# Two probability buffers used in turn, and an earlier place in VectorE's program for the key rotation and the values' low halves

### What is the reference?

```python
hn = rms_norm(h, norm_gain)
q, k, v, g_attn, u_pool, g_pool = split(hn @ w_in)        # 1024, 128, 128, 1024, 1024, 1024 columns
a = swa_sink_attention(rope(q), rope(k), v, sinks)        # 16 heads of 64, 2 key/value heads,
                                                          # chunks of 64; keys: own and previous chunk, 16 meta, a sink
p = multiscale_pool(u_pool)                               # trailing means over 2, 4, 8, 16, then a product per group
h = h + concat[a * silu(g_attn), p * silu(g_pool)] @ w_out
out = rms_norm(h, final_norm_gain)[16:]
```

### Which lines change?

`prob` becomes two tiles. Chunks 0 and 2 use `prob_a`, chunks 1 and 3 `prob_b`; `prob_a` lies where the query tokens were and where the mixed activations are written later. The exponentials of chunk c wait for the transposes of chunk c-2. In VectorE's program the rotation of the keys moves from after the split of unit step RSTD_AT+3 to before the split of step RSTD_AT+2, and the values' low halves move from step RSTD_AT+4 to the end of step RSTD_AT+2. No operation is added or left out.

```diff
+        prob_a = sb("prob_a", [P, PAIRS, KEYS], where=region)
...
-        prob = sb("prob", [P, PAIRS, KEYS])
+        prob_b = sb("prob_b", [P, PAIRS, KEYS])
...
+        def prob(c):
+            return (prob_a, prob_b)[c % 2]
...
-                if c > 0:
-
-                    act.wait_ge(p_tp, KVH * c)
+                if c > 1:
+
+                    act.wait_ge(p_tp, KVH * (c - 1))
                 for j in range(PAIRS):
-                    nc.scalar.activation(prob[:, j, :], ps[:, 2 + j // 3, KEYS * (j % 3):KEYS * (j % 3 + 1)], ACT.Exp,
+                    nc.scalar.activation(prob(c)[:, j, :], ps[:, 2 + j // 3, KEYS * (j % 3):KEYS * (j % 3 + 1)], ACT.Exp,
...
                 if n == RSTD_AT + 1:
                     mean_squares()
+                if n == RSTD_AT + 2:
+                    rotate_keys()
                 for m in SPLITS_AT[n]:
                     split(m)
+                if n == RSTD_AT + 2:
+                    values_low()
                 for g in range(2):
                     if n == ROTATE_AT[g]:
                         rotate_queries(g)
                 if n == RSTD_AT + 3:
                     queries_low(0)
-                    rotate_keys()
-                if n == RSTD_AT + 4:
-                    values_low()
```

More of the change, by code:

```diff
@@ L230, in build @@
         region.close()
+        region = ExitStack()
+        prob_a = sb("prob_a", [P, PAIRS, KEYS], where=region)
+        region.close()
         mix_h = sb("mix_h", [P, KT, TOK], F32R)
@@ L481, in divide @@
                     nc.gpsimd.tensor_tensor(
-                        prob[:, js, :], prob[:, js, :],
+                        prob(c)[:, js, :], prob(c)[:, js, :],
                         stat[:, c % 2, 5, js].unsqueeze(2).broadcast_to([P, PPK, KEYS]), ALU.mult).then_inc(p_norm, 1)
@@ L1245, in probs @@
                 for j in range(PPK):
-                    tp(ps[:, 5, ts(j, P)], prob[:, PPK * v + j, 0:BAND], ident[:])
+                    tp(ps[:, 5, ts(j, P)], prob(c)[:, PPK * v + j, 0:BAND], ident[:])
                 for j in range(PPK):
-                    last = tp(ps[0:META, 6, ts(j, P)], prob[:, PPK * v + j, BAND:KEYS], ident[:])
+                    last = tp(ps[0:META, 6, ts(j, P)], prob(c)[:, PPK * v + j, BAND:KEYS], ident[:])
                 last.then_inc(p_tp, 1)
```

### What does the profiler show before the change?

One profiled execution on the slowest core, in us unless ns is written; L12 is line 12 of the kernel. 1 busy time (PEld: TensorE's weight loads), 2 busy tenths in 40 slices (PEclk: granted clock), 3 DMA queues, 4 the chain that ended last, 5 costly groups with the idle time before them and its releaser, 6 DMA issues.

```text
span 338.3 us, 5129 instructions; the slowest of 8 cores (335.5 to 338.3 us)
## 1 busy us (share of the span) xinstructions
PE 324.8 (96%) x1969; PEld 287.8 (85%) x1969; DVE 236.5 (70%) x333; ACT 186.0 (55%) x337; POOL 60.4 (18%) x59
## 2 busy tenths in 40 slices
PE   8889999999999999999999999999999999999990
PEld 6578889888889899999999989888888888888790
DVE  2578976849998796388785869996974565564612
ACT  4578965392744761735856465765444553444322
POOL 0000757600000020041184502000000030030300
PEclk9999999999999999999999999999999999999997
DMA  6999895016588675055454433766767785856033
GB/s 153 269 312 339 289 325 205 2 65 183 146 236 253 201 227 183 9 181 176 137 186 126 175 99 134 209 196 194 241 201 222 213 233 192 229 141 223 27 124 124
DMA packets 20056, 62.42 MB, mean 185 GB/s; under 512 B 2752, under 2 KB 3520, under 8 KB 19904
## 3 DMA queue, kind: packets, MB, share of 16 engines
q1 hardware_dynamic: 19888, 62.10, 59.4%
q10 hardware_dynamic: 144, 0.01, 0.0%
HBM read 60.00 MB, written 2.10 MB: 184 GB/s over the span
## 4 chain that ended last, share of the span: by engine, by line
PE 29%; DMA 15%; DVE 14%; issue 8%; ACT 8%; ACTq 0%; POOLq 0%; POOL 0%; DVEq 0%
DMA raw<-in_weights 15%; PE ps L1146 9%; DVE wl L768 6%; PE ps L1147 4%; PE ps L1065 4%; PE ps L1067 4%; PE ps L1066 4%; ACT wh L510 3%; ACT xw_h L510 2%; DVE xw_l L768 2%; PE ps L1235 1%; PE ps L1234 1%; DVE gate L877 1%; ACT prob L632 1%; PE ps L1248 1%
## 5 line engine op out<-in xcount | busy, mean ns | idle before, releaser
L768 DVE TENSOR_TENSOR wl<-raw,wh 128x1024 fp32r<-128x1024 f32 x71 | 92.8, 1314 | 46.0 <-ACT wh L510 45.9
L510 ACT ACTIVATE wh<-raw 128x1024 fp32r<-128x1024 f32 (+1 forms) x77 | 78.0, 1026 | 46.6 <-DMA raw<-in_weights 35.7
L1146 PE MATMUL ps<-act,wh 128*128 128x512 f32 x256 | 90.7, 398 | 0.3 <-DVE mixed L880 0.3
L1147 PE MATMUL ps<-act,wl 128*128 128x256 f32 x256 | 71.7, 280 | 0.0
L1146 PEld LDWEIGHTS ps<-act,wh 128*128 128x128 f32 x256 | 48.1, 188 | 11.6 <-issue 0.5
L1147 PEld LDWEIGHTS ps<-act,wl 128*128 128x128 f32 x256 | 48.4, 189 | 0.0
L1065 PE MATMUL ps<-act,wl 128*128 128x258 f32 (+3 forms) x128 | 36.8, 287 | 0.0
L1066 PE MATMUL ps<-act,wh 128*128 128x258 f32 (+3 forms) x128 | 36.2, 283 | 0.0
L1067 PE MATMUL ps<-act,wh 128*128 128x258 f32 (+3 forms) x128 | 36.1, 282 | 0.0
L768 DVE TENSOR_TENSOR xw_l<-raw,xw_h 128x1024 fp32r<-128x1024 f32 x16 | 19.6, 1226 | 17.3 <-ACT xw_h L510 17.3
L510 ACT ACTIVATE xw_h<-raw 128x1024 fp32r<-128x1024 f32 x16 | 17.0, 1060 | 20.2 <-DMA raw<-in_weights 20.2
(11 more groups left out here) (163 smaller groups left out, 651.4 us busy)
## 6 DMA issues: line engine op xcount, KB each, us to landing
raw<-in_weights SPq DMA_DIRECT2D x87, 512.0 KB, 4.6
h<-in_weights SPq DMA_DIRECT2D x11, 512.0 KB, 11.5
h<-in_x_own SPq DMA_DIRECT2D x4, 512.0 KB, 6.3
out<-h SPq DMA_DIRECT2D x8, 256.0 KB, 3.2
raw<-in_weights SPq DMA_DIRECT2D x6, 256.0 KB, 6.0
xt<-in_x_t SPq DMA_DIRECT2D x6, 256.0 KB, 13.4
halo_t<-in_x_halo_t SPq DMA_DIRECT2D x4, 256.0 KB, 13.1
fg<-in_fgain SPq DMA_DIRECT2D x1, 1024.0 KB, 8.7
```

The lines of the kernel that those rows point to most:

```text
L510: return nc.scalar.activation(dst, src, ACT.Copy, scale=scale)
L768: tt(split_slot(n, wl, xw_l), raw_buf(n), split_slot(n, wh, xw_h).bitcast(F32), ALU.subtract).then_inc(w_low, 1)
L1146: mm(ps[:, bank, :], w_h, act[:, k, :, HALO:COLS], start=k == 0, stop=False)
L1147: return mm(ps[:, bank, 0:TOK], w_l, act_h[:, k, HALO:COLS], start=False, stop=k == KT - 1)
```

### What were the times without the change?

| what | before |
|---|---|
| time, median of 2 runs (lowest to highest) | 348.7 us (340.16 to 357.24) |
| profiled execution | 341.25 us, span of its slowest core 338.3 us, all cores 335.5 to 338.3 us |
| TensorE matmul (PE), busy | 324.8 us, 96% of the span |
| VectorE (DVE), busy | 236.5 us, 70% |
| ScalarE (ACT), busy | 186.0 us, 55% |
| GpSimd (POOL), busy | 60.4 us, 18% |
| granted TensorE clock, the eight cores | 0.991 to 0.995 of full speed |

### Did it help?

The edit hardly moved the run time (-0.42%).

| | before | after |
|---|---|---|
| median time | 340.57 us (23 runs) | 338.97 us (24 runs) |
| ratio | | 0.9958, 95% interval 0.9947 to 0.997 |
| profiled execution, span of its slowest core | 338.3 us | 336.5 us |
| matmuls busy, core 0 | 324.8 us, 96% | 323.7 us, 97% |

The change made the kernel about 1.4 us faster (0.0042 of 340.57; by the interval 1.0 to 1.8 us). Eight of the 23 runs of before and two of the 24 of after took 356 us and more, one of them among the two first times of before, whose median was therefore 348.7; the ratio leaves these runs out, and without them the medians are 340.25 and 338.88 us.

A forecast was written before the change was run, and what follows sets the result against it. The prediction took TensorE to bound the kernel where the change acts. From 341.25 us profiled it took off 0.5 us and 0.3 us, with a little more for unlisted late starts: 340.0 us, range 336.5 to 346.0 us.

The forecast's parts named there:

- TensorE bounds the kernel: Where the change acts: TensorE's matmuls are nearly always busy, so VectorE or ScalarE changes return only moments TensorE stands still.
- the earlier rotation and low halves clear VectorE ahead of the first gate tile: First gate tile: VectorE is free before evacuating it, which removes TensorE's wait of 0.3 us.
- both terms: TensorE's wait for the attended values at L954, 0.5 us, and for the first gate tile's evacuation, 0.3 us.
- a little more: Extra gain, given no size, where the backlog comes back in matmuls that start late without being listed.
- The slower case: VectorE, waiting for ScalarE's keys and values, stalls the weight ring up to 8.0 us: about 349 us; over 2% slower, 0.04.

### Why was the prediction right, and where its sum was short?

**That TensorE bounds the kernel, and only its own standstills can come back, was right.** Between the first query transposes and the first output matmul the kernel took 160.09 us before and 158.56 after, as the mean of the cores; the difference of 1.53 us agrees with the gain of the timed runs (ratio 0.9958, 1.4 us of 340.57). ScalarE's exponentials had stood 8.3 us for the transposes of the chunk before; of that, and of what it held up behind it, TensorE felt less than an eighth.

**The main cause is ScalarE's wait for the single probability buffer, which cost TensorE about 0.92 us between the second product of probabilities and values and the third.** That stretch took 11.34 us before, 10.42 us with the change, 10.43 us with the second buffer alone, and 11.34 us again with both tiles present and the old wait put back. Another 0.08 us follows in the next stretch (12.34 and 12.26 us). How 8 us became 0.9 us can be followed in core 1 of the kernel before. VectorE's and then TensorE's lines (start, us, instruction, idle time before it):

```profile
140.25 2.36 DVE L768 TENSOR_TENSOR wl<-raw,wh 128x1024 fp32r<-128x1024 f32 x2 [7.97 <-ACT wh L510]
...
149.36 1.23 DVE L768 TENSOR_TENSOR wl<-raw,wh 128x1024 fp32r<-128x1024 f32 x1 [1.44 <-ACT wh L510]
...
153.69 0.68 DVE L930 TENSOR_TENSOR pm<-ps,pm 16x512 fp32r<-16x512 f32 x1 [0.96 <-ACT pm L510]
...
155.00 0.68 DVE L954 SCALAR_TENSOR_TENSOR mixed<-ps,mixed 128x512 f32<-128x512 f32 x1
```

```profile
145.31 0.28 PE L1268 MATMUL ps<-pm,vm 96*128 96x256 f32 x1
145.61 0.66 PE L1246 MATMUL ps<-ident,prob 128*128 128x128 f32 x4
...
155.01 0.28 PE L1067 MATMUL ps<-act,wh 128*128 128x264 f32 x1
155.82 0.35 PE L1065 MATMUL ps<-p_h,v_l 128*128 128x256 f32 x1 [0.53 <-DVE mixed L954]
156.01 0.28 PE L1066 MATMUL ps<-p_h,v_h 128*128 128x256 f32 x1
```

While ScalarE stood at the exponentials, VectorE got no high half for 7.97 us. It then worked off the backlog until 155.68 us with 2.4 us of idle time, and its evacuation of the first chunk's attended values (L954), which frees the bank, came after TensorE was there: 0.69 us lost. TensorE had lived on weights made ahead meanwhile. The other 0.23 us of the 0.92 went earlier, behind the second product: the transposes of the next probabilities (L1246) began 0.30 us after the start of the product's last matmul, where it is 0.12 in the kernel after, and the second of them came 0.06 us later than it does there. They need the probabilities that GpSimd has divided. VectorE, still at its backlog, let that division start at 144.41 us only, and its first half ended at 145.56; TensorE's weight load shows the wait:

```profile
145.61 0.42 PEld L1246 LDWEIGHTS ps<-ident,prob 128*128 128x128 f32 x4 [0.23 <-POOL prob L481]
```

In core 1 of the kernel after, the evacuation ended 4.6 us before TensorE came to the product (147.63 + 0.68 = 148.31, and 152.88):

```profile
147.63 0.68 DVE L960 SCALAR_TENSOR_TENSOR mixed<-ps,mixed 128x512 f32<-128x512 f32 x1
```

```profile
152.88 0.28 PE L1072 MATMUL ps<-p_h,v_l 128*128 128x256 f32 x1
```

The two ends of this are shown by the runs with the buffer alone and with the old wait; the steps between are read from the trace.

**That the earlier rotation and low halves clear VectorE ahead of the first gate tile was right.** From the key transposes to the gate matmul behind them TensorE took 1.18 us before and 0.57 after; with these moves alone 0.57, with the buffer alone 1.22. In core 1 of the kernel before, VectorE made the values' low halves and a weight's low half (L845 and L768) right ahead of the gate tile's evacuation, which ended at 85.28 + 0.42 = 85.70 us, after TensorE's key transposes (84.72 + 0.82 = 85.54 us); in core 1 of the kernel after it ended at 80.49 + 0.43 = 80.92 us, 2.7 us before TensorE's next gate matmul. VectorE and TensorE before, then the same two after:

```profile
82.33 0.42 DVE L845 TENSOR_TENSOR v_l<-v_raw,v_h 128x256 fp32r<-128x256 f32 x1
...
83.42 1.23 DVE L768 TENSOR_TENSOR wl<-raw,wh 128x1024 fp32r<-128x1024 f32 x1
84.57 0.68 DVE L877 TENSOR_REDUCE mixed<-ps 128x256 f32<-128x512 f32 x1
85.28 0.42 DVE L880 TENSOR_TENSOR mixed<-mixed,rstd_row 128x256 f32<-128x256 f32 x1
```

```profile
84.72 0.82 PE L1218 MATMUL ps<-ident,k_twice 128*128 128x128 f32 x6
85.85 0.47 PE L1146 MATMUL ps<-act,wh 128*128 128x512 f32 x1 [0.32 <-DVE mixed L880]
```

```profile
80.49 0.43 DVE L886 TENSOR_TENSOR mixed<-mixed,rstd_row 128x256 f32<-128x256 f32 x1
```

```profile
83.09 0.82 PE L1225 MATMUL ps<-ident,k_twice 128*128 128x128 f32 x6
83.66 0.48 PE L1153 MATMUL ps<-act,wh 128*128 128x512 f32 x1
```

With the low halves early alone, and with the rotation early alone, TensorE took 0.57 us as well: either move does it by itself. At the stalls themselves the parts add up: 0.92 + 0.08 us with the buffer alone, 0.61 with the moves alone, and all of it with the change. Over the whole stretch to the output projection they give 1.00 and 0.43 us beside 1.53; the moves alone show less there because seven of their eight cores, against four of before, had the gate matmuls in the slower of two spacings (last section).

**Where the sum was short: the size of both terms.** The prediction sized them at 0.5 and 0.3 us, 0.8 in all, from two waits that the profile lists for TensorE's matmuls; the starts of the matmuls show 1.00 us (0.92 + 0.08) and 0.61. First, the list counts idle time from the end of a matmul, and matmuls overlap: in this stretch each is drawn 0.28 us long and the next starts 0.12 us after it. In the lines above, 0.81 us pass from the start at 155.01 to the next instead of 0.12, so 0.69 us are lost where 0.53 are listed, and the matmul behind it comes 0.19 us later instead of 0.12. Second, the 0.23 us at the transposes stand in the list of waits too, but as a wait of TensorE's weight load and not of a matmul, and the prediction left them out. In core 0, from which it read its rows:

```profile
PEld ps L1246 <- POOL prob L481: 0.2, 1, 0.2
```

The Trainium skill (Perfetto Trace Analysis, section "Identifying the Most-Contended Engine") warns that TensorE's matmul busy share does not tell how close a kernel comes to the roofline (the best that the engine can do), because matmuls are pipelined. This trace agrees: from 145 to 146 us of core 1 of before, where those transposes began 0.18 us late, the matmuls are still busy for 0.98 us of the 1.00.

For starts that are late without being listed the prediction did allow "a little more", but worked out no figure for it: 340.0 us is 1.25 us below its start, 0.45 more than its two terms. That this comes so near to the 1.4 us measured is luck. Most of the distance to 338.97 us is in the start: it was 341.25 us, the time of the profiled execution, where the timed runs of before have a median of 340.57, 0.68 us less. The range of 336.5 to 346.0 us would have held a kernel with no gain at all; what bears the mechanism out is the stretches, not that the time fell inside it.

**The slower case did not come.** The fear was that VectorE, by waiting for ScalarE's evacuation of keys and values before it rotates the keys, would hold up the weights. VectorE did wait 2.0 us there (core 1), and no wait of TensorE is listed in that stretch (20.00 of 20 us busy from 60 to 80 us in core 5): it had weights in hand.

### What carries over to other kernels?

An engine that waits in order holds back all that stands behind it in its program; what such a wait costs is the slack that the bounding engine runs out of later, here about 1 us for 8 us, most of it 20 us after the wait had ended (136.16 and 155.82 us in core 1). Size a stall of TensorE by the starts of its matmuls and compare with the same stretch elsewhere, because idle time that is listed from the end of a matmul leaves out what the overlap of matmuls hides, and look at the waits of its weight loads too. Where one of two moves already gives all the slack that is needed, the other gives no time.

### What did the runs show that was not expected?

- The 64 gate matmuls behind the key transposes took 11.17 to 11.18 us on four cores of the kernel before and 11.37 to 11.39 us on the other four, at a granted clock of 1.00, with no wait listed; after, on two and six cores. The difference is spread over all 64, about 3 ns each. The two levels occur in every kernel of this study but the one with the key rotation early alone, which has the slower on all cores. With VectorE's old order 8 of 16 cores (two kernels) had the faster level, with one or both of the moves 8 of 40 (five kernels). So the new order may have a part in it, which would cost some of the gain; where the levels come from was not tried and stays open.
- VectorE's subtraction for a low half took 2.10 us instead of 1.23 where it ran beside GpSimd's division of the probabilities, and a 0.42 us operation behind it took 1.36 us. The lines of core 1 before, VectorE's and then GpSimd's:

```profile
144.54 2.10 DVE L768 TENSOR_TENSOR wl<-raw,wh 128x1024 fp32r<-128x1024 f32 x1
146.56 1.36 DVE L889 SCALAR_TENSOR_TENSOR dif<-s_a,u_buf 128x256 f32<-128x256 f32 x1
```

```profile
144.41 3.23 POOL L481 TENSOR_TENSOR prob<-prob,stat 128x576 f32<-128x576 f32 x2 [11.44 <-DVE stat L925]
```

The Trainium skill (SBUF — State Buffer, section "SBUF: two separate sides") says that an operation of VectorE with two inputs in SBUF and one of GpSimd that reads SBUF exclude each other. These runs agree, and they show exclusion rather than sharing: above, the first of the two divisions took 1.15 us, the least of all eight in that core, although the subtraction began inside it, and the second 2.13 us. With the second buffer alone, VectorE's subtraction began 0.06 us before the second division in core 1: it took 1.23 us and the division 2.17. In core 5 it began 0.005 us after the division: it took 2.22 us and the division 1.15. The one that starts first takes its shortest time, and the other takes about 1 us more. The division is in the kernel after too, where a low half beside it took 1.99 us in core 1.
